# Opening pass of a streaming encoder layer: input groups and weight blocks interleaved

## The edit

Three things. First, the loads: SyncE's queue takes only group 0, in four quarters; GpSimd waits for the first of these, and its queue then takes weight blocks and the other groups mixed, in the order of `FIRST_LOADS`. Second, the 25 opening steps go by `FIRST`, and no longer group by group. Third, the norms: those of groups 0 and 1 are done ahead of ScalarE's and VectorE's own parts of the steps, and those of groups 2, 3 and 4 at fixed places in the new order (the numbers are places in `FIRST`, counted from 0). Beside that each matmul of a step waits for its own slice of `hT`, where the first matmul waited for all eight.

```diff
+FIRST = [(0, 0), (0, 1), (1, 0), (1, 1), (2, 0), (2, 1), (3, 0), (3, 1), (0, 2), (1, 2), (2, 2), (3, 2),
+         (4, 0), (4, 1), (4, 2), (0, 3), (1, 3), (2, 3), (3, 3), (4, 3), (0, 4), (1, 4), (2, 4), (3, 4), (4, 4)]
+FIRST_LOADS = ["w0", "x1", "w1", "w2", "x2", "w3", "x3", "w4", "x4", "w5", "w6"]
+SQUARES = {3: [(2, range(4))], 4: [(2, range(4, 8))], 9: [(3, range(4))], 10: [(3, range(4, 8))],
+           14: [(4, range(4))], 15: [(4, range(4, 8))]}
+STATS = {0: [(1, range(8))], 5: [(2, range(8))], 10: [(3, range(4))], 11: [(3, range(4, 8))],
+         15: [(4, range(4))], 16: [(4, range(4, 8))]}
+ROOTS = {5: 2, 11: 3, 16: 4}
+NORMED = {6: [(2, range(4))], 7: [(2, range(4, 8))], 12: [(3, range(4))], 13: [(3, range(4, 8))],
+          17: [(4, range(4))], 18: [(4, range(4, 8))]}
+def pieces(g):
+    return 4 if g < 2 else 2
...
-        for g in range(NG):
-            for j in head:
-                yield "gu", qi, j, g
+        for j, g in FIRST if (f, qi) == (1, 0) else [(j, g) for g in range(NG) for j in head]:
+            yield "gu", qi, j, g
...
# TensorE, a gu step
-                    pe.wait_ge(HN, norm, g, KC - 1)
...
                         for kc in range(KC):
+                            pe.wait_ge(HN, norm, g, kc)
...
-                    if f == 1 and qi == 0 and g + 1 < NG and j in (1, 2):
-                        for kc in range(4 * j - 4, 4 * j):
-                            stat(1, g + 1, kc)
+                    if f == 1 and qi == 0:
+                        for x, kcs in STATS.get(FIRST.index((j, g)), []):
+                            for kc in kcs:
+                                stat(1, x, kc)
...
# ScalarE, behind the Silu of a step
-                    if f == 1 and qi == 0 and g + 1 < NG:
-                        if j < 2:
-                            for kc in range(4 * j, 4 * j + 4):
-                                square(1, g + 1, kc)
-                        elif j == 2:
-                            rstd(1, g + 1)
+                    if f == 1 and qi == 0:
+                        at_ = FIRST.index((j, g))
+                        for x, kcs in SQUARES.get(at_, []):
+                            for kc in kcs:
+                                square(1, x, kc)
+                        if at_ in ROOTS:
+                            rstd(1, ROOTS[at_])
...
# ScalarE, ahead of all steps
-        for kc in range(KC):
-            square(1, 0, kc)
-        rstd(1, 0)
+        for g in range(2):
+            for kc in range(KC):
+                square(1, g, kc)
+            rstd(1, g)
...
# VectorE: behind the product of a step, and ahead of all steps
+                    if f == 1 and qi == 0:
+                        for x, kcs in NORMED.get(FIRST.index((j, g)), []):
+                            for kc in kcs:
+                                normed(1, x, kc)
...
-        for kc in range(KC):
-            normed(1, 0, kc)
+        for g in range(2):
+            for kc in range(KC):
+                normed(1, g, kc)
...
# GpSimd's queue
-        for i in range(NSLOT):
-            load(i)
+        pool.wait_ge(XIN[0][0], "x")
+        for x in FIRST_LOADS:
+            if x[0] == "w":
+                load(int(x[1]))
+            else:
+                load_x(int(x[1]))
...
# SyncE's queue
-        for g in range(NG):
-            for hf in range(2):
-                Q.dma_start(out=X[g][:, 4 * hf:4 * hf + 4, :], in_=xin[:, g, 4 * hf:4 * hf + 4, :]).then_inc(*XIN[g][hf]("x"))
+        for x in range(4):
+            Q.dma_start(out=X[0][:, 2 * x:2 * x + 2, :], in_=xin[:, 0, 2 * x:2 * x + 2, :]).then_inc(*XIN[0][x]("x"))
+        sp.wait_ge(XIN[NG - 1][1], "x")
```

More of the change, by code:

```diff
@@ L293, in program @@
     COL = signal("colv_in", 16)
-    XIN = [[signal("x_in%d%d" % (g, hf), 16) for hf in range(2)] for g in range(NG)]
+    XIN = [[signal("x_in%d%d" % (g, hf), 16) for hf in range(pieces(g))] for g in range(NG)]
     RING = [signal("ring%d" % i, 16) for i in range(NSLOT)]
@@ L624, in square @@
             if k == 1:
-                act.wait_ge(XIN[g][kc // 4], "x")
+                act.wait_ge(XIN[g][kc * pieces(g) // KC], "x")
                 if g:
@@ L775, in normed @@
             if k == 1:
-                dve.wait_ge(XIN[g][kc // 4], "x")
+                dve.wait_ge(XIN[g][kc * pieces(g) // KC], "x")
             V.scalar_tensor_tensor(
@@ L794, in ffn @@
                     i += 1
-                    if f == 1 and qi == 0 and g + 1 < NG and j in (3, 4):
-                        for kc in range(4 * j - 12, 4 * j - 8):
-                            normed(1, g + 1, kc)
+                    if f == 1 and qi == 0:
+                        for x, kcs in NORMED.get(FIRST.index((j, g)), []):
+                            for kc in kcs:
+                                normed(1, x, kc)
                     if f == 2 and i <= 6:
@@ L1019, in ffn, with load_x @@
                     load_wo(1, 1)
-        for i in range(NSLOT):
-            load(i)
+        def load_x(g):
+            n = KC // pieces(g)
+            for x in range(pieces(g)):
+                G.dma_start(out=X[g][:, n * x:n * x + n, :], in_=xin[:, g, n * x:n * x + n, :]).then_inc(*XIN[g][x]("x"))
+        pool.wait_ge(XIN[0][0], "x")
[4 more added lines that the diff above has]
+                load_x(int(x[1]))
         G.dma_start(out=cb[:, 2, :], in_=ident).then_inc(*IDN("ident"))
```

## What the kernel has to compute

```python
def rmsnorm(x, g):
    xf = x.astype(jnp.float32)
    y = xf * lax.rsqrt(jnp.mean(xf * xf, axis=-1, keepdims=True) + EPS)
    return (y * g.astype(jnp.float32)).astype(x.dtype)

def half_swiglu(x, g, w_in, w_out):          # D_MODEL 1024, D_FF 2816
    h = rmsnorm(x, g)
    gate, up = jnp.split(h @ w_in, 2, axis=-1)
    return x + 0.5 * ((jax.nn.silu(gate) * up) @ w_out)

def layer(x, hist, p):
    ...
    x = half_swiglu(x, norm_ffn1, ffn1_w_in, ffn1_w_out)     # here
    h = rmsnorm(x, norm_mix); z = h @ w_in                   # pooling, attention, gates
    ...
    x = half_swiglu(x, norm_ffn2, ffn2_w_in, ffn2_w_out)
```

## Baseline

| | before |
|---|---|
| median of 3 runs, us | 1505.53 (1505.33 to 1677.79) |
| profiled execution: its own time, us | 1504.49 |
| its span in the profile, us | 1503.4 |
| TensorE matmul busy, us (share of the span) | 1433.7 (95%) |
| VectorE, ScalarE, GpSimd busy | 42%, 26%, 11% |
| TensorE share of the chain that ended last | 92% |
| granted TensorE clock of the eight cores | 0.985 to 0.986 |

### Its profile

The page is one execution under the profiler, slowest core; times in us unless marked ns, Lnnn a source line. Parts: engine busy times, 40 slices in busy tenths (PEclk is TensorE's granted clock), DMA queues, the critical chain, the costliest instruction groups (busy, mean ns, idle before and its releaser), DMA issues.

```text
span 1503.4 us, 23154 instructions; the slowest of 8 cores (1501.5 to 1503.4 us)
## 1 busy us (share of the span) xinstructions
PE 1433.7 (95%) x8282; PEld 785.4 (52%) x8282; DVE 633.5 (42%) x1191; ACT 388.1 (26%) x638; POOL 163.7 (11%) x237
## 2 busy tenths in 40 slices
PE   4788999999999988996999999999999999999999
PEld 1344555555555545553677555555555555555554
DVE  1324523512432276565566444486253262243225
ACT  3441011011011244664555322243101101100110
POOL 1001000000000006635000000153000000000000
PEclk9889999999999999998999999999999999999999
DMA  9705142042001233206011361215513204100005
GB/s 221 169 0 85 21 74 39 1 71 42 15 15 29 43 148 111 34 14 96 15 32 33 89 183 30 43 50 81 97 21 49 51 15 70 30 15 1 1 24 208
DMA packets 43727, 88.80 MB, mean 59 GB/s; under 512 B 25472, under 2 KB 27072, under 8 KB 42336
## 3 DMA queue, kind: packets, MB, share of 16 engines
q0 software_dynamic: 16464, 48.14, 20.0%
q1 hardware_dynamic: 27152, 39.18, 8.0%
HBM read 114.97 MB, written 18.38 MB: 89 GB/s over the span
## 4 chain that ended last, share of the span: by engine, by line
PE 92%; DVE 3%; ACT 2%; issue 2%; DMA 1%; POOL 0%; DVEq 0%; ACTq 0%; SPq 0%; POOLq 0%
PE ps L387 42%; PE ps L405 21%; PE ps L467 5%; PE ps L559 4%; PE ps L587 4%; PE ps L593 4%; PE ps L610 3%; DVE hT L777 2%; PE ps L570 2%; PE ps L528 1%; PE ps L492 1%; PE ps L369 1%; DMA X<-xin 1%; PE ps L454 1%; PE ps L461 1%
## 5 line engine op out<-in xcount | busy, mean ns | idle before, releaser
L387 PE MATMUL ps<-hT,ring 128*128 128x448 bf16 (+1 forms) x3520 | 662.6, 351 | 27.2 <-DVE hT L777 25.9
L387 PEld LDWEIGHTS ps<-hT,ring 128*128 128x128 bf16 x3520 | 347.3, 99 | 340.1 <-issue 44.5
L791 DVE TENSOR_TENSOR Abuf<-ps,sl 128x448 bf16<-128x448 f32 (+1 forms) x220 | 134.5, 611 | 527.3 <-PE ps L387 508.6
L405 PE MATMUL ps<-Abuf,Wo 128*128 128x448 bf16 (+1 forms) x1760 | 330.9, 347 | 0.0
L663 ACT ACTIVATE sl<-ps 128x448 bf16<-128x448 f32 (+1 forms) x220 | 117.0, 533 | 755.1 <-PE ps L387 752.7
L405 PEld LDWEIGHTS ps<-Abuf,Wo 128*128 128x128 bf16 x1760 | 172.2, 98 | 150.7
L810 DVE SCALAR_TENSOR_TENSOR X<-ps,X 128x448 f32<-128x448 f32 (+1 forms) x320 | 195.6, 611 | 118.4 <-PE ps L405 115.5
L996 POOL DMA_DIRECT2D ring<-wst x71 | 38.1, 540 | 1019.5 <-PE ps L387 764.8
L777 DVE SCALAR_TENSOR_TENSOR hT<-X,colv,rstd 128x448 bf16<-128x448 f32 (+1 forms) x120 | 85.5, 743 | 25.6 <-ACT rstd L651 25.6
L467 PE MATMUL ps<-hT,ring 128*128 128x448 bf16 (+2 forms) x480 | 93.9, 347 | 0.0
L467 PEld LDWEIGHTS ps<-hT,ring 128*128 128x128 bf16 x480 | 47.4, 99 | 38.8 <-issue 0.2
(11 more groups left out here) (100 smaller groups left out, 801.3 us busy)
## 6 DMA issues: line engine op xcount, KB each, us to landing
ring<-wst POOLq DMA_DIRECT2D x63, 512.0 KB, 6.0
Wo<-wo POOLq DMA_DIRECT2D x12, 768.0 KB, 15.0
X<-xin SPq DMA_DIRECT2D x10, 896.0 KB, 31.6
xsp<-X SPq DMA_DIRECT2D x5, 1792.0 KB, 5.7
X<-xsp SPq DMA_DIRECT2D x5, 1792.0 KB, 18.4
y_out<-X SPq DMA_DIRECT2D x6, 896.0 KB, 3.6
ring<-wst POOLq DMA_DIRECT2D x8, 384.0 KB, 6.6
Wo<-wo POOLq DMA_DIRECT2D x4, 512.0 KB, 19.1
```

What stands on the lines that cost most here:

```text
L387: mm = T.matmul(ps[:, bk, 0:n], lhsT=w[:, kc, 128 * half:128 * half + 128], rhs=hT[:, kc, c0s[g]:c0s[g] + n], start=(kc == 0), stop=(kc == ...
L405: mm = T.matmul(ps[:, bk, 0:n], lhsT=Wo[qi % 2][:, jj, 128 * m:128 * m + 128], rhs=Abuf[:, jj, c0s[g]:c0s[g] + n], start=(jj == 0), stop=( ...
L791: V.tensor_tensor(out=Abuf[:, j - QUARTERS[qi][0], c0s[g]:c0s[g] + n], in0=ps[:, ffn_bank[f, kind, qi, a, b, 1], 0:n], in1=slt[i % 3][:, 0:n],
```

## Measured

Change in run time: -1.5%.

The ratio of the changed kernel to the kernel before is 0.9848, 95% interval 0.983 to 0.9865: 22.9 us less (20 to 26), about 1482.7 us, where 1480 was forecast.

What follows compares the result with a forecast made beforehand. TensorE was taken to bound the kernel, unfed only in the opening. The opening pass would end at 113 to 114 us instead of 138.74, 25 us less with the rest the same: 1480 us, range 1474 to 1487.

Steps and rivals of the forecast that it cites:

- The opening pass: The 25 opening steps, ending at 138.74 us before, were to end at 113 to 114 us, 25 us less.
- the end of the paced half of step 1: Step 1, after group 1's root near 25 us, was to be paced again by products until about 31 us.
- the matmuls left: After the paced part of step 1, the 400 matmuls left were to take about 76 us, to 107.
- 3.5 at group 2: Before group 2, stats two steps ahead: last product some 10.5 us behind them against 6.2 of steps, about 3.5 us lost.
- half a microsecond each at groups 3 and 4: Entries into groups 3 and 4, with stats three steps ahead, were each to lose about half a microsecond.
- one or two spells at the low clock: In the opening pass, one or two spells of TensorE at the low clock, 2.6 us each.
- The loads came later than forecast: Opening loads: group 0 near 11 us, w0 near 12, x1 near 18, x2 near 31, staying ahead of the steps.
- The root of group 1: In the opening, group 1's stats stand behind step 0, so its root was to come near 25 us.
- The way to a slower kernel: Group loads on GpSimd's queue at half rate, late groups stalling TensorE some 10 us each: about 1515 us; slower, chance 0.02.
- the 30 us of four changes of group: Opening: idling about 4.8 us plus 2.5 to 2.6 at low clock per change, and the first load's delay: about 30 us.

## Afterwards

### Why the prediction was right, and what it missed

The main cause of the 22.9 us is the smallest part of the diff: each matmul waits for its own slice of the normed group, where the first one waited for all eight. With that edit alone, in the 25 opening steps only, the kernel before took 1490.88 us, 14.0 us less (11 to 17). The changed kernel without it took 1493.18 us and kept 11.9 of the 22.9 us. In the traces TensorE's waiting for products in the opening fell from 25.9 to 9.5 us with that edit alone, and only to 21.7 us with the new order and places alone. Added alone it is worth 14.0 us where the order is worth 7.2; taken out of the changed kernel it costs 11.0 us where the loads cost about 6. The order was not taken out by itself.

How it works is seen where a group is entered. Before, TensorE stood empty for 4.8 us while VectorE made the eight products, and then ran its next 5 us at a granted clock of 0.50 to 0.54, mostly the lower of its two levels (1.2 of 2.4 GHz): 14 or 15 matmuls. With the slice wait it runs one matmul per product, and in the 5 us behind that it ran 21 matmuls at a clock of 0.76, 23 at 0.84, or 27 at 1.00. An estimate from one core of the kernel before with this wait in all steps: of the 14.2 us by which its opening ended earlier, some 6.6 are matmuls moved under the products (35 at 0.19 us), and the rest is left for the clock.

The new order with its places for the norms was worth 7.2 us alone, and 2.7 us, not clear of the noise, where the slice wait was there already, since both act on the same waits and the same low clock. The loads brought about 6 us with the other two parts there: with the loads of before put back the kernel took 1488.55 us, 16.7 us less than before, and only groups 0 and 1 were waited for. The three parts alone were not all measured: the new loads were not tried in the old order.

Point by point:

- The opening pass, 25 steps of 16 matmuls, was said to end at 113 to 114 us, where it had ended at 138.7. It ended at 113.4, 114.1, 115.0 and 116.4 on cores 4 to 7. The rest of the kernel took 1365.7 us on the last of these (core 5), 1364.7 before, so the gain is the opening's alone, as said.
- The addition of these terms slipped. The forecast's own terms are 31 us to the end of the paced half of step 1 (the first step on group 1, whose first eight matmuls run one behind each product), 76 for the matmuls left, 3.5 at group 2, half a microsecond each at groups 3 and 4, and one or two spells at the low clock of 2.6 us. They make 114.1 us with one spell and 116.7 with two, and so 1481 to 1483.5 us for the kernel; 113 to 114 leaves the second spell out. The slowest of cores 4 to 7 had two and ended at 116.4. That is most of the 2.7 us by which the time was missed: the terms held better than their sum.
- One or two spells at the low clock were allowed for, 2.6 us each. Core 5 had both, behind the start of step 1 (clock 0.51 and 14 matmuls from 31.8 to 36.6 us) and at group 2; core 4 had the second, and in the same 4.8 us at step 1 ran 24 matmuls at 0.90. Ten matmuls are 1.9 of the 3 us between the ends of the pass on the two cores.
- The loads came later than forecast. Group 0 was said to land near 11 us, the first weight block near 12, group 1 near 18, and the first matmul to come near 15. On core 4 ScalarE had the last of group 0 at 11.7 and the last of group 1 at 20.9, the weight block landed at 15.7 and the first matmul, which waited for it, came at 16.0; on core 5 group 0 was there near 12.6, group 1 at 23.7, and the first matmul came at 16.8. That these misses of 1 to 6 us moved the later terms by less than one is in part luck: the stats of group 1 (the eight matmuls that sum its squares) stand behind step 0, which ended at 23.1 and 23.8 us, and on core 5 the last squares ended at 24.7, only 0.6 us ahead of the last stat.
- The root of group 1 was put near 25 us, the end of the paced half of step 1 near 31: 25.4 and 31.8 on core 5. Right within a microsecond.
- 3.5 us lost at group 2, and a spell of low clock of 2.6 with it, because its stats stand only two steps ahead. On core 5 that place lost 3.3 us to the wait and 1.8 to the clock. With the norm of group 2 one place earlier the clock stayed at 1.00 there, the pass ended at 109.2 to 112.1 us, and the kernel took 1479.38 us, about 3 us less than the changed one. The mechanism is right, and its size nearly so.
- The way to a slower kernel, group loads on GpSimd's queue at half the rate: they ran at 293 GB/s, worked out from that queue's bytes and busy time with its other loads at the 158 GB/s of before, and on core 5 ScalarE waited for no group behind the second. It did not come.

What the prediction missed most is not in its sum but in its reading. It counted the 30 us of four changes of group as what the change works on, and used the slice wait only as a pace ("paced by products"). Read so, the order looks like the cause; the runs show that the slice wait carries the most of what was measured part by part.

### What to carry to other kernels

Where a producer writes an operand in slices and the consumer takes it slice by slice, wait slice by slice, first of all: here one line was worth 14 us where reordering the work around the same wait was worth 7. When parts of a change remove the same loss, undo each alone and add each alone; the gains do not add (14.0 and 7.2 made 16.7). And count the places between a norm's statistics and its first use: two steps of 3 us were too few for 10.5 us of root and products, three were nearly enough.

### What the runs showed of the hardware

Sparse work keeps TensorE's clock part of the time. In the kernel before, on the slowest core, the 5 us behind an empty entry of 4.8 us ran at a granted clock of 0.50 to 0.54 in all four changes of group. Behind entries with six or seven matmuls in 4.1 to 4.2 us it was 0.76, 0.84, 1.00 and 1.00 in one execution, and behind waits of 1.8 us, with the new order alone, it stayed at 1.00. So the gain of such a fill varies from entry to entry, and from core to core: in one stretch of 4.8 us of the changed kernel one core ran 14 matmuls at 0.51, another 24 at 0.90.

One reading of the granted clock has to be held against the count of matmuls: in the first step of the kernel before, the trace gives 1.00 from 24.9 to 29.9 us, but only 14 matmuls ran in these 5 us, as many as at 0.50 later.

Changing ScalarE's function from Exp to Silu cost 1.28 us for the table and nothing more that the trace shows: on core 5 Exp ended at 52.35 us, the table load ran from 52.37, and Silu began at 53.66. The Trainium skill ("ScalarE: Activation LUTs", What ACT_TABLE_LOAD costs) gives about 1283 ns for the load and about 1380 ns of drain; the first agrees, the second is not seen here.
